# First feed-forward stage of a hybrid decoder layer: the four weight sums of every pair on VectorE

**Profiler page.** The page is one execution under the profiler, slowest core; times in us unless marked ns, Lnnn a source line. Parts: engine busy times, 40 slices in busy tenths (PEclk is TensorE's granted clock), DMA queues, the critical chain, the costliest instruction groups (busy, mean ns, idle before and its releaser), DMA issues.

```text
span 735.9 us, 12690 instructions
## 1 busy us (share of the span) xinstructions
PE 730.0 (99%) x4686; PEld 650.9 (88%) x4686; DVE 581.1 (79%) x1081; ACT 438.1 (60%) x803; POOL 174.5 (24%) x190
## 2 busy tenths in 40 slices
PE   9999999999999999999999999999999999999998
PEld 8998987878997878778888999999999888799997
DVE  5478888779886877766667988888886888797987
ACT  7768487756677887654456655566656444533341
POOL 3110347424556544300012222223220000000000
PEclk9999999999999999999999999999999999999999
DMA  9621222011112121103533233333332323324442
GB/s 336 254 81 49 78 88 84 32 29 58 58 58 58 29 63 54 58 30 109 185 108 113 87 115 116 97 105 90 111 116 86 113 88 91 110 87 115 116 126 76
DMA packets 22861, 71.00 MB, mean 96 GB/s; under 512 B 2448, under 2 KB 5648, under 8 KB 22544
## 3 DMA queue, kind: packets, MB, share of 16 engines
q1 hardware_dynamic: 22800, 70.19, 31.0%
HBM read 68.08 MB, written 2.10 MB: 95 GB/s over the span
## 4 chain that ended last, share of the span: by engine, by line
PE 93%; DVE 4%; POOL 1%; issue 1%; ACT 1%; DVEq 0%; POOLq 0%
PE psum L2151 26%; PE psum L2153 26%; PE psum L2152 26%; PE psum L2159 5%; PE psum L2348 4%; PE psum L2325 2%; PE psum L2326 2%; POOL nrstd L962 1%; DVE cmp_in L1618 1%; DVE q_st L1642 1%; PE psum L2166 1%; PE psum L2320 1%; PE psum L2219 0%; PE psum L2402 0%; PE psum L2388 0%
## 5 line engine op out<-in xcount | busy, mean ns | idle before, releaser
L1061 ACT ACTIVATE w_hi<-stage 128x512 fp32r<-128x512 f32 (+4 forms) x149 | 114.9, 777 | 31.8 <-PE psum L2153 26.2
L2151 PE MATMUL psum<-hT_hi,w_hi 128*128 128x256 f32 (+1 forms) x324 | 113.3, 350 | 0.0
L2152 PE MATMUL psum<-hT_lo,w_hi 128*128 128x256 f32 (+1 forms) x324 | 107.2, 331 | 0.0
L2153 PE MATMUL psum<-hT_hi,w_lo 128*128 128x512 f32 (+1 forms) x264 | 90.7, 343 | 0.0
L1486 DVE TENSOR_TENSOR w_lo<-stage,w_hi 128x1024 fp32r<-128x1024 f32 (+4 forms) x58 | 56.8, 985 | 39.1 <-ACT w_hi L1061 35.7
L1061 ACT ACTIVATE w_hi<-s_sum 128x1024 fp32r<-128x1024 f32 x46 | 48.8, 1060 | 54.9 <-PE psum L2153 48.7
L2152 PE MATMUL psum<-a_lo,w_hi 128*128 128x512 f32 (+1 forms) x224 | 77.0, 344 | 0.0
L1249 ACT ACTIVATE prob<-prob,neg_max 128x128 f32<-128x128 f32 (+3 forms) x96 | 53.8, 560 | 28.4 <-DVE neg_max L1700 27.6
L1025 POOL TENSOR_TENSOR w_lo<-stage,w_hi 128x512 fp32r<-128x512 f32 x46 | 59.3, 1296 | 39.7 <-ACT w_hi L1061 39.6
L2151 PE MATMUL psum<-t_hi,w_hi 128*128 128x256 f32 x240 | 67.9, 283 | 0.0
L2152 PE MATMUL psum<-t_lo,w_hi 128*128 128x256 f32 x240 | 67.9, 283 | 0.0
(11 more groups left out here) (316 smaller groups left out, 2034.5 us busy)
## 6 DMA issues: line engine op xcount, KB each, us to landing
stage<-in_panels SPq DMA_DIRECT2D x104, 512.0 KB, 3.5
xT_in<-in_xT SPq DMA_DIRECT2D x8, 260.0 KB, 4.9
x_in<-in_x SPq DMA_DIRECT2D x4, 512.0 KB, 7.1
phi<-in_phi SPq DMA_DIRECT2D x2, 1024.0 KB, 6.4
x2T<-in_xT SPq DMA_DIRECT2D x1, 2048.0 KB, 9.1
stage<-in_panels SPq DMA_DIRECT2D x8, 212.0 KB, 5.0
stage<-in_panels SPq DMA_DIRECT2D x4, 408.0 KB, 3.1
stage<-in_panels SPq DMA_DIRECT2D x4, 384.0 KB, 5.1
```

The costliest lines, as they stand in the source:

```text
L1061: return nc.scalar.activation(dst, src, ACT.Copy, scale=scale)
L2151: mm(dst, a_h, b_h, start=start, stop=False)
L2152: mm(dst, a_h, b_l, start=False, stop=False)
L2153: return mm(dst, a_l, b_h, start=False, stop=stop)
```

**Timings so far.**

| | before |
|---|---|
| median time | 737.98 us |
| profiled execution, its span | 737.66 us, 735.9 us |
| TensorE matmul (PE) busy | 730.0 us, 99% |
| VectorE (DVE) busy | 581.1 us, 79% |
| ScalarE (ACT) busy | 438.1 us, 60% |
| GpSimd (POOL) busy | 174.5 us, 24% |
| chain that ended last, by engine | PE 93%, DVE 4% |
| 400 to 560 us: PE, DVE, ACT, POOL busy | 160.00, 136.82, 97.28, 40.51 us |
| VectorE's `low_first` waiting for GpSimd's last sum, 410 to 562 us | 8.8 us in 14 waits |

**Computes.**

```python
SEQ, D_MODEL, D_FF = 512, 1024, 4096      # one sequence, float32
...
        x = x + merged @ w_out[l]
        h2 = rms_norm(x, g_mlp[l])
        x = x + jnp.square(jax.nn.relu(h2 @ w_ff1[l])) @ w_ff2[l]
```

**Patch.** GpSimd's loop over the pairs is taken out, and VectorE calls its own function for sums 2 and 3, which it already used for pair 0, between `sum_s12` and `sum_67` of every pair but the last.

```diff
@@ gpsimd
-            for n in range(1, PAIRS):
-                (a11, a12), (a21, _), _, _ = pair_panels(n)
-                p = FF1 + PLAIN + 2 * n
-                wait_loaded(pool, p)
-                wait_loaded(pool, p + 1)
-                if n >= 2:
-                    wait_full(pool, ("pair", n - 2, 3))
-                if n == 1:
-
-                    pool.wait_ge(ss_lo_done, 1)
-                nc.gpsimd.tensor_tensor(s_sum[n % 2][:, 2, :], a11, a21, ALU.subtract).then_inc(s34_done, 1)
-                pool.wait_ge(s12_done, 2 * n + 2)
-                nc.gpsimd.tensor_tensor(s_sum[n % 2][:, 3, :], a12, s_sum[n % 2][:, 1, :], ALU.subtract)\
-                    .then_inc(s34_done, 1)
@@ vector
                 sum_12(n)
                 if n + 1 < PAIRS:
                     sum_s12(n + 1)
+                    sum_s34(n + 1)
                 sum_67(n)
                 if n + 1 < PAIRS:
                     low_first(n + 1)
```

**Estimate beforehand.** TensorE was taken to bound the stage at 10.08 us a pair; about 0.5 us more in each of four VectorE turns with a reciprocal would cost 4 x 0.5 = 2.0 us, giving 740.0 us, range 738.4 to 741.2 us.

**Effect.** Change in run time: +0.31%.

| | before | after |
|---|---|---|
| median of 12 runs, timed together | 738.44 us (737.53 to 740.56) | 741.0 us (740.0 to 741.49) |
| ratio | | 1.0031, 95% interval 1.0024 to 1.0038 |
| profiled execution, its span | 737.66 us, 735.9 us | 741.29 us, 739.6 us |
| VectorE (DVE) busy | 581.1 us | 590.1 us |
| GpSimd (POOL) busy | 174.5 us | 136.8 us |

The kernel became slower by 0.31%, that is 738.44 x 0.0031 = 2.3 us (1.8 to 2.8 us).

What follows compares the result with a forecast made beforehand.

Steps and rivals of the forecast that it cites:

- The net of the move: In each turn of VectorE's loop: two sums add 1.20 us, the dropped GpSimd wait saves 0.62 to 0.7, net about 0.5 us.
- The slack: Before the change, low_first ended 1.05 us before it was needed at 430.51 and just when needed at 471.87: used up.
- The loss: In the four turns with a reciprocal, about 10.8 us each after the change: TensorE stands still about 4 x 0.5 = 2.0 us.
- Later turns: VectorE's turns after the reciprocals: from 9.31 to 9.8 us, still under 10.08, so no further loss, but nothing won back.
- GpSimd slowing VectorE's sums: Where both engines ran at once, GpSimd slowed some VectorE sums; that stops, helping mostly where there is slack anyway.
- The rival that would have made it nearly harmless: low_first needed 0.7 us later, or first pairs gain as much: about 1 us lost, 739.0 us; chance of within 0.2%: 0.30.

**Why the prediction was right.**

The prediction said that TensorE bounds the stage and needs VectorE's `low_first` before each pair of weight panels, that the move lengthens each turn of VectorE's loop (from one `low_first` to the next) by about 0.5 us, that only the four turns with a reciprocal then exceed TensorE's 10.08 us a pair, and that about 2.0 us are lost there for good: 740.0 us, slower. Measured were 741.0 us against 738.44, 2.3 us more (1.8 to 2.8 us).

The main cause of the slower kernel is that VectorE's `low_first` comes too late for pairs 4, 5 and 6. Four turns of VectorE's loop in a row, those that also hold a reciprocal, take 10.80 us where TensorE takes 10.08 (0.87 us of them VectorE itself waits for ScalarE), and once the slack, the time by which `low_first` ends before it is needed, is used up, TensorE waits for the difference: 0.69 + 0.72 + 0.72 = 2.13 us in the trace. Moving only those four turns' sums to VectorE brought the same three waits and 1.0025 of the time before. With all sums on VectorE, but the reciprocals apart from each other and the reload of `x2T` (an input transfer ahead of this stage) in parts, the kernel took 738.14 us, against 738.57 us with GpSimd's sums and the same reload; putting the reciprocals apart changed nothing where GpSimd made the sums, 738.70 against 738.56 us.

Point by point:

- The net of the move, forecast as 1.20 us more and 0.62 to 0.7 us of waiting less, so about 0.5 us a turn: right. A turn with a reciprocal went from 10.30 us (430.51 to 440.81 us before) to 10.80 us, an undisturbed one without from 9.31 to 9.81 us. The row of VectorE before that ends the first of these turns:

```profile
440.81 1.23 DVE L1896 TENSOR_TENSOR w_lo<-stage,w_hi 128x1024 fp32r<-128x1024 f32 x1 [0.62 <-POOL s_sum L1053]
```

- The slack, forecast to be spent already before the change when the fourth long turn ended: right. Before the change pairs 2 to 5 began on time and pair 6, behind the fourth long turn, 0.08 us late (its load came 0.20 us after the one ahead instead of 0.12):

```profile
472.94 0.19 PEld L2153 LDWEIGHTS psum<-t_hi,w_lo 128*128 128x128 f32 x1
473.14 0.19 PEld L2151 LDWEIGHTS psum<-hT_hi,w_hi 128*128 128x128 f32 x1
```

After the change pair 3 still began on time, and pairs 4 to 6 did not.
- The loss, forecast as four turns of 0.5 us: the sum was right to 0.1 us, though it appears as three waits of 0.7 us. The first long turns are paid out of the slack, and from then on a turn costs its whole excess over TensorE's 10.08 us, not only what the change added. That the sum is so close is in part luck: the four long turns together grew from 41.36 to 43.20 us, by 1.84 and not by 2.0, and 0.2 us that the forecast did not count came from ahead of them, where `low_first` of pair 2 ended 0.80 us before that pair began and no longer 1.00.
- Later turns, forecast at 9.8 us and free of loss: right, 9.81 us. With the sums of the ten pairs outside the long turns alone on VectorE, TensorE began pairs 5 and 6 late by 0.46 us together, and the ratio was 1.0009 (1.0001 to 1.0018), with a wait of 1.39 us at pair 0 in the profile that goes with the reload of `x2T`. So ten of the fourteen moves cost little; that they cost nothing was not shown by this run alone.
- GpSimd slowing VectorE's sums, forecast to stop and to help little: right. Before, VectorE's sums beside one of GpSimd's took up to 1.67 us in the pairs; after, 0.69 us. Two rows of the kernel before show the collision, GpSimd's instruction and then VectorE's, by their timelines:

```profile
487.17 1.30 POOL L1051 TENSOR_TENSOR s_sum<-stage 128x512 f32<-128x512 f32 x1 [6.02 <-DMA stage<-in_panels]
```
```profile
487.68 1.34 DVE L1880 TENSOR_TENSOR s_sum<-stage 128x512 f32<-128x512 f32 x1
```

VectorE's sum began 0.51 us into GpSimd's and ended at 489.02, 0.55 us after GpSimd's end at 488.47; alone it takes 0.69 us. The Trainium skill's page "SBUF — State Buffer", section "SBUF: two separate sides", says that VectorE and GpSimd share a pair of ports, and that whichever starts first, GpSimd or a VectorE instruction with two inputs in SBUF against a GpSimd one that reads SBUF, as here, holds the pair as a lock for its whole length, so that the other is blocked rather than slowed. The trace agrees: VectorE's 1.34 us are the rest of GpSimd's instruction and most of its own length. But all nine of VectorE's sums that took over 0.8 us before fell on turns without a reciprocal, which had time to spare. Only the fourth long turn held a collision, with another VectorE instruction (1.77 us instead of 0.68), and most of that went into the wait for ScalarE: the turn took 10.44 us where the other three took 10.30 or 10.31, so the end of the collisions gave back some 0.14 us.

- The rival that would have made it nearly harmless, a need for `low_first` some 0.7 us later than read, or as much won in the first pairs from a quiet GpSimd: wrong. TensorE resumed 0.05 us after `low_first` ended (454.48 to 454.53 us), and the quiet GpSimd gave back the 0.14 us just told.

The forecast of 740.0 us was 1.0 us below the median measured. Of this, 0.46 us is the kernel before, 738.44 us in these runs against the 737.98 us from which the forecast started, and the rest is within the interval of the difference.

**What to carry to other kernels.**

An engine that is idle for 9% of a stage may still be the one that holds it up (VectorE after the change, busy for 146.0 of the 160 us from 400 to 560): compare the time of each turn of its loop with the time that the bottleneck takes for the same turn, one by one, and follow the slack from turn to turn. Here work moved to such an engine was nearly free in turns shorter than the bottleneck's, and in longer ones it cost their whole excess once the slack was gone. Long turns that stand in a row can be mended by order alone: with the four reciprocals apart and the reload in parts, the same work on VectorE took 0.9991 of the time before (0.9982 to 0.9999). And ask of a long turn what it waits for itself: 0.87 us of these went into waiting for a copy that stood on ScalarE behind a step that became ready later, more than the 0.72 us by which they were too long. Whether putting that copy first would have been enough was not tested.

**What the runs showed of the hardware that was not expected.**

One transfer of 2 MB from HBM took between 9.1 and 10.5 us from issue to landing in six profiles of kernels that are the same up to that point. With 9.1 us VectorE waited 3.2 us for it and TensorE, at pair 0, not at all; with 10.5 us VectorE waited 4.7 us and TensorE, 45 us later, 1.39 us. That wait is 0.19% of the kernel's time, enough to blur comparisons of kernels that differ by 0.1%. Cut into four parts, the transfer no longer showed as a wait in either of two profiles, where VectorE's first addition waited for TensorE instead.

For two-input subtractions of 128 x 512 float32 GpSimd took 1.30 us and VectorE 0.68 to 0.69 us. The Trainium skill's "GPSIMD Engine Reference", section "4.1 Engine selection", gives about twice VectorE's time for two-input operations; the trace agrees, with a factor of 1.9. In this stage that was no reason to move the work, since GpSimd had the time.
